# A recurrent layer's inputs in another order, and TensorE multiplying the identity while norms are made

## The edit

The order of the recurrence's inputs: r is mixed first, in two halves with a signal each, so that its split can begin after the first half; the products of w and a stand between columns of the r product, on banks 4 to 7; the gate's products stand between the rows of the v product. GpSimd's loads of the masks and rows of the chunks wait for the mix of g and the split of v instead of for the gate. The tiles are placed otherwise so that these can stand beside each other. The factor of the decays goes into the exponentials. Ahead of and between the transposes at a boundary of stages, `turn_over` multiplies the identity with itself, 512 columns a time, into a bank that nobody reads then.

```diff
+TURNS, TURNS_CLOSE, TURNS_MIX, TURNS_Y = (24, 6, 4), (16, 8, 4), 16, 32
...
     # Tensor.run
-        self.close_first("10")
+        e.wait_ge(*s.used(self.k.begin["peer1", "q"] - 1))
+        self.turn_over(TURNS_CLOSE[0], 3)
+        self.turn_split("10", self.t.resid, lambda tb: s.norm_v(("x", "10", tb)), over=(0, TURNS_CLOSE[1], 0), spare=3)
         self.peer(1)
         self.close_first("11")
-        self.turn_normed("pre00")
+        self.turn_over(TURNS[1], 7)
+        self.turn_split("pre00", self.t.pre["pre00"].xn, lambda tb: s.norm_v(("xn", "pre00", tb)),
+                        over=(0, 0, TURNS[2]), spare=7)
         self.ffn("00", "pre00")
         self.rwkv()
-        self.turn_normed("pre04")
+        self.turn_normed("pre04", "post03")
...
+    def turn_over(self, n, bank):
+        e, ident = self.e, self.t.ident_r
+        for _ in range(n):
+            e.matmul(self.t.bank[bank][:, :].rearrange("p (c k) -> p c k", c=4), ident[:, :], bcast(ident[:, :], 1, 4),
+                     start=True, stop=True)
...
     # turn_split
         for tb in range(TB):
+            self.turn_over(over[tb], spare)
             if ready:
                 e.wait_ge(*ready(tb))
             for n in range(KT // 4):
                 self.turn4(first_bank + 2 * tb + n, src[:, tb, n * HALF:(n + 1) * HALF], (tag, tb, n))
...
+        self.turn_over(over[TB], spare)
+
+    def turn_normed(self, tag, after):
+        self.turn_over(TURNS[0], 3)
+        self.e.wait_ge(*self.s.norm_v(("r", after, TB - 1)))
+        self.turn_split(tag, self.t.pre[tag].xn, lambda tb: self.s.norm_v(("xn", tag, tb)), over=(TURNS[1], 0, TURNS[2]),
+                        spare=7)
+
+    def close_first(self, tag, spare=7):
+        self.turn_split(tag, self.t.resid, lambda tb: self.s.norm_v(("x", tag, tb)), over=TURNS_CLOSE, spare=spare)
...
     # Tensor.rwkv
+        self.turn_over(TURNS[0], 3)
+        e.wait_ge(*s.norm_v(("r", "post01", TB - 1)))
+        self.turn_over(TURNS[1], 3)
         for tb in range(TB):
             e.wait_ge(*s.norm_v(("xn", "pre02", tb)))
             for n in range(2):
                 self.turn4(4 + 2 * tb + n, r.v[:, tb, n * HALF:(n + 1) * HALF], ("rw_u", tb, n))
-        e.wait_ge(*self.k.loaded("rwkv_in"))
-        for n, (name, w1, w2) in enumerate((("w", r.w1, r.w2), ("a", r.a1, r.a2))):
-            e.wait_ge(*s.state_v(("mix", (1, 4)[n])))
-            e.wait_ge(*s.turned_copy(("rw_u", 1, 1)))
-            self.lora_in(n, name, w1, 64, r.xm[n])
-        for n, (name, w2) in enumerate((("w", r.w2), ("a", r.a2))):
...
+        self.turn_over(TURNS_MIX, 3)
         e.wait_ge(*s.state_v(("split", "r")))
         for j in range(KT):
-            e.wait_ge(*(s.state_s(("lora", "a", j + 4)) if j < 4 else s.evac(("rw_r", j - 4))))
+            if j >= 4:
+                e.wait_ge(*s.evac(("rw_r", j - 4)))
             self.cols(begin["rwkv", "r"] + j, j % 4, xh, xl)
+            if j == 1:
+                e.wait_ge(*self.k.loaded("rwkv_in"))
+                e.wait_ge(*s.turned_copy(("rw_u", 1, 1)))
+                e.wait_ge(*s.state_v(("mix", 1)))
+                self.lora_in("w", 4, r.w1, 64, r.xm[1])
+            elif j == 2:
+                e.wait_ge(*s.state_v(("mix", 4)))
+                self.lora_in("a", 5, r.a1, 64, r.xm[0])
+            elif j == 4:
+                self.lora_out("w", 0, r.w2)
+            elif j == 6:
+                self.lora_out("a", 1, r.a2)
...
     # in the v product, after row piece k
+            elif k == 4:
+                e.wait_ge(*s.state_v(("mix", 5)))
+                e.wait_ge(*s.state_v(("kk", KT - 1)))
+                self.lora_in("g", 2, r.g1, P, r.xm[1])
...
+            elif k == 6:
+                e.wait_ge(*s.state_s(("hid", "g")))
+                e.wait_ge(*s.state_s(("bonus", 1)))
+                for tb in range(TB):
+                    for h in range(2):
+                        last = e.matmul(bank[2 * tb + h][:, :], r.hid[0][:, tb * P:(tb + 1) * P],
+                                        r.g2[:, h * HALF:(h + 1) * HALF], start=True, stop=True)
+                        last.then_inc(s.state_t.tick(("gate", tb, h)), 1)
         self.chunks()
+        e.wait_ge(*s.state_s(("y_new", 1, 3)))
+        self.turn_over(TURNS_Y, 7)
         self.turn_split("rw_y", r.y, lambda tb: s.state_v(("y", 1)))
...
     # Vector.rwkv
-        self.mix(1, 0)
-        self.mix(4, 1)
-        e.wait_ge(*s.state_t(("lora", "w")))
-        self.mix(0, 0)
+        self.mix(0, 0, "r")
         self.split("r", r.xm[0], t.xt_hi, t.xt_lo)
-        e.wait_ge(*s.state_t(("lora", "a")))
-        self.mix(2, 1)
-        self.split("k", r.xm[1], r.two_hi, r.two_lo)
+        self.mix(1, 1)
         for j in range(KT):
             self.piece(begin["rwkv", "r"] + j)
             if j == 0:
+                e.wait_ge(*s.state_v(("split", "r")))
+                self.mix(4, 0)
+            elif j == 2:
+                e.wait_ge(*s.state_t(("lora", "w")))
+                self.mix(2, 1, "k")
+            elif j == 5:
+                self.split("k", r.xm[1], r.two_hi, r.two_lo)
+                e.wait_ge(*s.state_t(("lora", "a")))
+                self.mix(3, 0, "v")
+            elif j == 7:
+                e.wait_ge(*s.state_s(("lora", "w", KT - 1)))
                 self.step(e.tensor_tensor_scan(cs_flat, flat(r.t), flat(r.ld), 0.0, ALU.mult, ALU.add))
...
     # Pool.rwkv
-        e.wait_ge(*s.state_v(("inputs",)))
-        e.wait_ge(*s.state_s(("gate", 1, 1)))
+        e.wait_ge(*s.state_v(("mix", 5)))
+        e.wait_ge(*s.state_v(("split", "v")))
         self.const("chunk", "gram_mask", r.gram_mask[:, :])
         self.const("chunk", "levels", r.levels[:, :])
         self.row("gn", "gn_g", r.gn_g[:, :])
```

More of the change, by code:

```diff
@@ L321, in place @@
         t.rwkv = r = Names()
+        full = [P, KT, SEQ]
+        with ExitStack() as c:
+            r.two_hi, r.two_lo = sb(c, "ri_two_hi", full, R32), sb(c, "ri_two_lo", full, R32)
         r.ar = sb(ctx1, "rw_ar", [P, KT, TB, 2, P])
@@ L325, in place @@
         r.bonus, r.carry = sb(ctx1, "rw_bonus", [P, TB, HEADS]), sb(ctx1, "rw_carry", [P, KT])
-        full = [P, KT, SEQ]
         with ExitStack() as c:
+            r.u, r.xm = sb(c, "ri_u", full), [sb(c, f"ri_xm{i}", full) for i in range(2)]
             r.ss = sb(c, "ri_ss", [P, TB, 3])
             r.head_ones = sb(c, "head_ones", [P, 128])
-            r.u, r.xx, r.r, r.ld = (sb(c, f"ri_{x}", full) for x in ("u", "xx", "r", "ld"))
-            r.xm = [sb(c, f"ri_xm{i}", full) for i in range(2)]
+            r.xx, r.r, r.ld = (sb(c, f"ri_{x}", full) for x in ("xx", "r", "ld"))
             r.t, r.dec = sb(c, "ri_t", full), sb(c, "ri_dec", full)
@@ L337, in place @@
                 r.w2, r.a2 = sb(c1, "ri_w2", [64, D]), sb(c1, "ri_a2", [64, D])
-            with ExitStack() as c1:
-                r.two_hi, r.two_lo = sb(c1, "ri_two_hi", full, R32), sb(c1, "ri_two_lo", full, R32)
             r.kk = sb(c, "ri_kk", full)
             r.inv_norm, r.spread = sb(c, "ri_inv_norm", [HEADS, SEQ]), sb(c, "ri_spread", [HEADS, D])
-        r.y = sb(ctx1, "rw_y", [P, TB, D])
         with ExitStack() as c:
             r.gram_mask, r.levels = sb(c, "gram_mask", [P, 256]), sb(c, "levels", [P, 128 * LEVELS])
-            r.gn_g, r.gn_b, r.gn_st = sb(c, "gn_g", [P, D]), sb(c, "gn_b", [P, D]), sb(c, "gn_st", [P, 2, HEADS])
+            r.gn_g, r.gn_b = sb(c, "gn_g", [P, D]), sb(c, "gn_b", [P, D])
+            r.gn_st, r.y = sb(c, "gn_st", [P, 2, HEADS]), sb(c, "rw_y", [P, TB, D])
             r.gram = sb(c, "rc_gram", [P, HEADS, 2, 2, P])
@@ L513, in run @@
         self.stick()
-        self.close_first("10")
+        e.wait_ge(*s.used(self.k.begin["peer1", "q"] - 1))
+        self.turn_over(TURNS_CLOSE[0], 3)
+        self.turn_split("10", self.t.resid, lambda tb: s.norm_v(("x", "10", tb)), over=(0, TURNS_CLOSE[1], 0), spare=3)
         self.peer(1)
         self.close_first("11")
-        self.turn_normed("pre00")
+        self.turn_over(TURNS[1], 7)
+        self.turn_split("pre00", self.t.pre["pre00"].xn, lambda tb: s.norm_v(("xn", "pre00", tb)),
+                        over=(0, 0, TURNS[2]), spare=7)
         self.ffn("00", "pre00")
         self.rwkv()
-        self.turn_normed("pre04")
+        self.turn_normed("pre04", "post03")
         self.ffn("01", "pre04")
-        self.turn_normed("kv_g")
+        self.turn_normed("kv_g", "post05")
         self.swa_kv()
-        self.turn_normed("pre10")
+        self.turn_split("pre10", self.t.pre["pre10"].xn, lambda tb: s.norm_v(("xn", "pre10", tb)))
         self.ffn("10", "pre10")
-        self.turn_normed("pre12")
+        self.turn_normed("pre12", "post11")
         self.swa()
-        self.turn_normed("pre14")
+        self.turn_normed("pre14", "post13")
         self.ffn("11", "pre14")
+    def turn_over(self, n, bank):
[3 more added lines that the diff above has]
+                     start=True, stop=True)
     def cols(self, n, bank, xh, xl):
```

(161 more changed lines are left out.)

4 lines of the change are left out of this document (removed).

## The program it belongs to

```python
def second_block(...):
    for layer in range(2):
        h = h + 0.5 * rms_norm(swiglu(rms_norm(h, g[0]), ...), g[1])     # pre00/post01, pre10/post11
        u = rms_norm(h, g[2])                                            # pre02, pre12
        m = rwkv7_time_mix(u, ...) if layer == 0 else swa_sinks(u, ...)
        h = h + rms_norm(m, g[3])                                        # post03, post13
        h = h + 0.5 * rms_norm(swiglu(rms_norm(h, g[4]), ...), g[5])     # pre04/post05, pre14/post15
        if layer == 0:
            kv = rms_norm(h, kv_norm_g) @ w_kv + b_kv                    # kv_g

def rwkv7_time_mix(x, ...):
    xx = x_prev - x
    xr, xw, xk, xv, xa, xg = [x + xx * mu[i] for i in range(6)]
    r, k, v = xr @ w_rkv[0], xk @ w_rkv[1], xv @ w_rkv[2]
    w = -softplus(-(w0 + tanh(xw @ w1) @ w2)) - 0.5
    decay = exp(-exp(w))
    a = sigmoid(a0 + (xa @ a1) @ a2)
    g = sigmoid(xg @ g1) @ g2
    kk = k * k_k, normalized by head
    k = k * (1 + (a - 1) * k_a)
    # then, step by step in time, by head of 64:
    #   S = S * decay + (S @ -kk) (kk * a)^T + v k^T ;  y = S @ r
    y = group_norm(y) * gn_g + gn_b + sum(r * k * r_k) * v
    return (y * g) @ w_o
```

## Where the time went without the edit

| what | value |
|---|---|
| time, median of 3 runs | 3372.72 us (3368.08 to 3373.74) |
| the profiled execution's own time | 3377.55 us |
| its span | 3375.7 us |
| mean granted TensorE clock | 0.957 |
| TensorE busy (matmul) | 3073.8 us, 91% |
| VectorE busy | 2208.8 us, 65% |
| ScalarE busy | 1719.0 us, 51% |
| chain that ended last | PE 84%, DVE 9%, ACT 4%, issue 2%, DMA 1% |
| transposes wait for the layer norms' residual | 47.8 us, 8 waits |
| transposes wait for `rw_y`, for `xn_kv_g` | 11.4 us, 12.5 us, 1 wait each |

### Its profile

The page is one execution under the profiler, slowest core; times in us unless marked ns, Lnnn a source line. Parts: engine busy times, 40 slices in busy tenths (PEclk is TensorE's granted clock), DMA queues, the critical chain, the costliest instruction groups (busy, mean ns, idle before and its releaser), DMA issues.

```text
span 3375.7 us, 53685 instructions
## 1 busy us (share of the span) xinstructions
PE 3073.8 (91%) x20400; PEld 2797.7 (83%) x20400; DVE 2208.8 (65%) x4065; ACT 1719.0 (51%) x2983; POOL 27.2 (1%) x52
## 2 busy tenths in 40 slices
PE   7799999999989799999999979968887997997797
PEld 6599999888868699999888869957786897996697
DVE  5769888766654689888766655566564555556554
ACT  4445577655545555677555544453332444445443
POOL 0000000000000000000000000000000000000000
PEclk9899999999989999999999989988899998998899
DMA  5255533455554255443555545523001554552354
GB/s 185 92 164 186 171 132 126 155 193 195 193 173 144 88 177 186 157 132 128 165 193 194 193 141 189 188 90 113 20 1 63 164 189 148 188 188 91 125 188 137
DMA packets 136928, 501.76 MB, mean 149 GB/s; under 512 B 15329, under 2 KB 15345, under 8 KB 136417
## 3 DMA queue, kind: packets, MB, share of 16 engines
q1 hardware_dynamic: 131040, 477.16, 43.6%
q0 software_dynamic: 5632, 21.17, 1.9%
HBM read 497.22 MB, written 1.05 MB: 148 GB/s over the span
## 4 chain that ended last, share of the span: by engine, by line
PE 84%; DVE 9%; ACT 4%; issue 2%; DMA 1%; POOL 0%; DVEq 0%; ACTq 0%; POOLq 0%; SPq 0%
PE bank L538 13%; PE bank L540 13%; PE bank L539 13%; PE bank L550 6%; PE bank L555 6%; PE bank L553 6%; PE bank L552 6%; PE bank L551 6%; PE bank L554 6%; PE bank L745 3%; PE bank L1005 1%; PE bank L995 1%; PE bank L570 1%; PE bank L1027 1%; DVE hot_j L1935 1%
## 5 line engine op out<-in xcount | busy, mean ns | idle before, releaser
L1635 DVE TENSOR_TENSOR w_lo<-w_raw,w_hi 128x1024 fp32r<-128x1024 f32 x910 | 1113.1, 1225 | 651.4 <-ACT w_hi L1120 642.3
L1120 ACT ACTIVATE w_hi<-w_raw 128x1024 fp32r<-128x1024 f32 x910 | 957.0, 1052 | 448.9 <-PE bank L540 278.9
L538 PE MATMUL bank<-xt_hi,w_hi 128*128 128x256 f32 x3872 | 1105.2, 285 | 23.9 <-DVE xt_lo L1645 13.5
L539 PE MATMUL bank<-xt_lo,w_hi 128*128 128x256 f32 x3872 | 1088.6, 281 | 0.0
L540 PE MATMUL bank<-xt_hi,w_lo 128*128 128x256 f32 x3872 | 1088.5, 281 | 0.0
L538 PEld LDWEIGHTS bank<-xt_hi,w_hi 128*128 128x128 f32 x3872 | 736.4, 190 | 33.2 <-DVE xt_lo L1645 16.9
L539 PEld LDWEIGHTS bank<-xt_lo,w_hi 128*128 128x128 f32 x3872 | 736.1, 190 | 3.7
L540 PEld LDWEIGHTS bank<-xt_hi,w_lo 128*128 128x128 f32 x3872 | 735.9, 190 | 0.0
L550 PE MATMUL bank<-w_hi,act_hi 128*128 128x512 f32 x512 | 199.4, 389 | 2.8 <-DVE act_lo L1956 2.8
L552 PE MATMUL bank<-w_lo,act_hi 128*128 128x512 f32 x512 | 199.2, 389 | 0.0
L551 PE MATMUL bank<-w_hi,act_hi 128*128 128x512 f32 x512 | 199.2, 389 | 0.0
(11 more groups left out here) (442 smaller groups left out, 4195.9 us busy)
## 6 DMA issues: line engine op xcount, KB each, us to landing
w_raw<-in_peer_u SPq DMA_DIRECT2D x256, 512.0 KB, 3.3
w_raw<-in_peer_v SPq DMA_DIRECT2D x256, 512.0 KB, 3.3
w_raw<-in_ffn_in SPq DMA_DIRECT2D x176, 512.0 KB, 3.4
w_raw<-in_ffn_out SPq DMA_DIRECT2D x88, 512.0 KB, 4.2
w_raw<-in_w_qkv SPq DMA_DIRECT2D x24, 512.0 KB, 3.7
w_raw<-in_peer_q SPq DMA_DIRECT2D x16, 512.0 KB, 3.4
w_raw<-in_rw_rk SPq DMA_DIRECT2D x16, 512.0 KB, 3.3
w_raw<-in_kv_k SPq DMA_DIRECT2D x12, 512.0 KB, 3.4
```

The costliest lines, as they stand in the source:

```text
L538: e.matmul(out, wh, xh[:, k, :], start=k == 0, stop=False)
L539: e.matmul(out, wh, xl[:, k, :], start=False, stop=False)
L1120: e.activation(self.t.hi[m % SPLIT][:, :], self.t.raw[m % RAW][:, :], ACT.Copy).then_inc(s.weights_hi.tick(m), 1)
L1635: e.tensor_tensor(t.lo[m % SPLIT][:, :], t.raw[m % RAW][:, :], t.hi[m % SPLIT][:, :].bitcast(F32), ALU.subtract).then_inc(s.weights_lo.tic ...
```

## A guess before measuring

TensorE was taken to bound nearly everywhere, except VectorE's mixes in the recurrence's inputs and the norms at stage boundaries; 3372.7 - 28 (recurrence) - 16 (boundaries) gave about 3328 us, 8 times in 10 between 3303 and 3350.

## Timing with the edit

The edit saved 1.0% of the run time.

| | time, median | range | ratio to the kernel before (95% interval) |
|---|---|---|---|
| before | 3371.09 us, 4 runs | 3368.08 to 3373.74 | |
| changed | 3336.53 us, 4 runs | 3333.01 to 3343.06 | 0.9898 (0.9882 to 0.9913) |

What follows compares the result with a forecast made beforehand.

Steps and rivals of the forecast that it cites:

- 28 us for the order: Recurrence's inputs: earlier r, products of w and a moved between its columns, idle time filled, constants loaded early; together about 28 us.
- The r product starts 18 to 19 us earlier: Recurrence's inputs: fewer VectorE steps ahead of r, so it would begin near 2227.5 instead of 2246, 18 to 19 us earlier.
- The small products of w and a give back 11 us: Recurrence's inputs: products of w and a, moved between r's columns, still cost time there, about 11 us (an estimate).
- The constants' load hides under v, worth 5.95 us: Recurrence's inputs: the load of the constants, 5.95 us on the chain before, would be hidden under v.
- About 15 us of idle and slow stretches filled: Recurrence's inputs up to 2366: of some 20 us with TensorE idle or slow-clocked, about 15 filled, the gate's tail included.
- The identity products, 1.5 us at each of 11 boundaries, 16 us: Stage boundaries: identity products raise the clock for the transposes, 3.69 to about 1.85 us; 1.5 us at each of 11, about 16.

## Afterwards

### Why the prediction was right

The main cause of the 34.6 us is the recurrence's new order, its early loads of constants included: with it alone, and no identity products, the kernel took 3345.85 us instead of 3371.15 us, 25.3 us less. The trace says the same: the first masked gram, with which the chunks begin on VectorE, came 173.2 us after the last product of the stage before in the old kernel, 148.2 us with the order alone and 147.3 us in the changed kernel. The identity products alone brought 14.9 us (3356.3 us), and on top of the order 9.3 us (3345.85 to 3336.53 us, medians of separate sets of runs). The forecast was 28 us for the order and 16 us for the products, 44 us together, 3328 us; both gains came, each somewhat smaller. Inside the 28 us some of the exactness is luck: terms that were off by about 3 us either way partly cancelled.

**The r product starts 18 to 19 us earlier: right, by a reason that was half of it.** From the last product of the stage before, r started at 46 us before and at 26.7 us after, 19 us sooner. The forecast said that the chain runs through VectorE's mixes. But in the trace of before it left VectorE after the first mix: 32 small products on TensorE (8.51 us, partly at the half clock), then 16 sigmoids on ScalarE (3.03 and 3.45 us), and only behind these, in ScalarE's own order, the rounding of r (1.81 us) that VectorE needed for the low part. Of the mixes, the order of two accounts for 3.5 us: with w's mix alone put back ahead of r's (one run), r started 3.5 us later and the first masked gram came 4.4 us later.

**The small products of w and a give back 11 us: too small.** At the full clock the four groups of them between r's columns take 3.60, 3.60, 3.65 and 3.65 us, 14.5 us.

**The constants' load hides under v, worth 5.95 us: right, and larger.** With the two waits of GpSimd put back alone, the first masked gram came 8.8 us later (156.1 instead of 147.3 us) and the kernel took 8.5 us more by the medians. The price is not the landing of the last load alone (5.95 us before, 7.68 us in that run), but also the wait for the gate and the issue of four loads.

**About 15 us of idle and slow stretches filled: about 12 us.** From r's start to the first masked gram the kernel before took 127.2 us and the changed one 120.6 us. The 6.6 us between them are 14.5 us of small products moved in, 8.8 us of constants moved out, and 12.3 us less idle and slow time, by subtraction and not measured by itself. The gate's products between the last rows of v are part of it: grams begin right behind v now.

**The identity products, 1.5 us at each of 11 boundaries, 16 us: right on average in the trace, not everywhere.** From the end of one stage to the end of the next one's first 192 products with weights, summed over nine boundaries, it is 16.0 us less in the changed kernel (376.4 to 360.4 us). Not all of this is the products': in two layer norms and at pre04 the chain passes through the load of a row for the norm, which is no part of the change, and these three loads took 20.0 us before, 17.5 us with the order alone and 18.6 us in the changed kernel. Without them it is 356.4 us before, 355.3 us with the order alone, 341.4 us with the products alone and 341.8 us with both: 13.5 to 15.0 us by the products, 1.5 to 1.7 us each. They are not even: 3.3 us at the first layer norm (44.7 to 41.4 us) and nothing at the first one of the second layer (43.8 us in both). Ahead of the recurrence's output the block of 32 products left 3.4 us of waiting, the clock fell, and the 16 transposes took 3.5 us as against 3.7 us. At the kv norm the start got worse by 1.4 us (49.1 to 50.5 us; 48.9 us with the products alone), since what ended last there was no clock: the load of the next gain, issued only when the split is done, then the norm that VectorE makes of it, then the low part of a weight piece. The chain of waits there in the changed kernel:

```profile
2795.22 3.69 PE bank L584 x16
...
2801.07 4.06 DMA g_pre<-in_rows
...
2806.43 0.13 DVE xn_pre L1743
...
2807.63 1.23 DVE w_lo L1686
2808.90 0.39 PE bank L552
```

That weight piece comes 26.2 us after the last product of the stage before, in the old kernel as in the new one. TensorE, done with its columns earlier, waits 2.7 us for it instead of 1.0 us, and in the column behind the wait the clock falls to the half level again.

That the products work by the clock is borne out by the traces: by the median clocks of four runs each TensorE is at the half level for some 264 us with the order alone, 160 us with the products and 117 us with longer blocks of them (36, 12 and 4 instead of 24, 6 and 4 at a norm, 45 instead of 32 ahead of the recurrence's output); the transposes ahead of that output, 3.7 us before, take 2.0 us with the longer blocks. The Trainium skill (TensorE: Matmul & The Clock Gate, HAM oscillation — how this bites in real kernels) says that a long enough wait between bursts of products puts the clock back to half, so that the next burst starts cold. The rows here agree: behind the 3.4 us of waiting ahead of the recurrence's output the clock was at 0.50 for most of the transposes.

But little of the time at the low level sets the end. The Trainium skill (TensorE: Matmul & The Clock Gate, Terms) puts the price of the low clock at the time spent there times the missing half; by that, the 43 us less of it with longer blocks would be worth some 22 us, an estimate from that rule of the Trainium skill. Here they were worth 1.6 us, within the noise (3336.53 to 3334.94 us), and the measurement decides. In the trace, too, the first 192 products behind the nine boundaries ended only 1.9 us sooner in sum (360.4 to 358.5 us). The two profiled executions lie further apart, 12.0 us in span (3341.1 and 3329.1 us) with 87 us less at the half level, but 6.1 us of that arose in the first attention, ahead of all of these products.

**Why 34.6 us and not 44 us.** By the medians the order brought 25.3 us for 28 us and the products on top of it 9.3 us for 16 us, which is the whole 34.6 us; but each of the two is known only to some 6 us. In the pair of profiled executions, whose spans also lie 34.6 us apart, the recurrence's inputs gained 25.8 us and the nine boundaries 16.0 us, and the changed kernel lost 5.4 us in the first attention, ahead of every changed instruction. There the clock of the changed kernel was low where that of before was not, first before, then changed:

```profile
110.00:120.00 10.00, 5.92 (x47) 4.97 (x45) 8.53 (x18) 7.63 (x22) 0.00 (x0) 1.00 0.00 0
```

```profile
110.00:120.00 10.00, 7.94 (x34) 6.74 (x34) 7.70 (x16) 6.75 (x19) 0.00 (x0) 0.50 0.00 0
```

That is not the change's doing: with GpSimd's two waits put back, which differs from the changed kernel only 2200 us later, the clock there was 1.00 and the stage ended at 152.9 us, against 158.5 us in the changed kernel and 153.1 us before. How much of this is in the other runs of the median isn't known; the changed kernel's four runs lie 10 us apart. Whether the two gains add up in full (25.3 and 14.9 us, 40.2 us) stays open, since each has an interval of some 6 us to either side.

### What to carry to other kernels

When an engine waits for an input, follow the chain through every engine that works ahead of it in program order: here two small products and their sigmoids, which r does not need, stood ahead of r on TensorE and ScalarE, and moving them behind r's first columns gave more than they cost. A load that waits for the end of a stage only because its tile overlaps one still in use is worth the memory to place it apart (8.5 us here). Before a small difference at a stage's start is put down to a change, look whether a load stands on the chain there: three loads that the change does not touch took 17.5 to 20.0 us here, from one execution to another. Products that only keep the clock up pay where a wait leaves TensorE's next real work as what ends last; look for that first, and do not count the time at the low clock.

### What the runs showed of the hardware that had not been expected

The mean granted clock is a poor measure of the time: with longer blocks the median clock of four runs rose from 0.976 to 0.9825 and the median time fell by 1.6 us; at the same clock of 0.978 one run took 3340.67 us with the longer blocks and one 3333.42 us without them. And the same instructions can get a different clock: in the first attention, from 110 to 120 us, the changed kernel stood at 0.50, and the same kernel with two waits changed 2200 us later stood at 1.00; the stage ended 5.6 us later in the first (158.5 and 152.9 us). The landing of a small load differs in the same way: the load of a row in the second layer norm took 5.97 us in the changed kernel and 7.40 us with longer blocks, and the norm waits for it.
